# Hybrid S5 and attention backbone on 8 cores: logits, exponential and logarithm of the attention's first stage computed one quarter ahead, with other PSUM banks and another ScalarE order

## The edit

`after(c, tt)` names the quarter that follows. TensorE computes the two logits of the following quarter in the present one, and those of the first quarter ahead of the loop; ScalarE computes Exp and Ln of the following quarter at the start of the present one. ScalarE's order in a quarter becomes: softplus of the next quarter; exponential for QE (e1), first v evacuation; exponential for KE (e2); second v evacuation. The second v pair has bank 6 in both halves, and all state products have bank 7, so in c = 0 the product of step k waits for T of step k - 1 where it waited for that of k - 2. The waits follow the new order. VectorE's order is unchanged.

```diff
--- before.py
+++ after.py
@@ -1482,15 +1482,16 @@
         j = c * NTT + tt - n
         return j // NTT, j % NTT
 
-    def v_bank(c):
-        return 6 if c == 0 else 5
+    def after(c, tt):
+        j = c * NTT + tt + 1
+        return (j // NTT, j % NTT) if j < 2 * NTT else None
 
     def pe_a(l, c):
 
 
-        def logits(d, tt):
-            o = d * 256 + c * 128
-            s_lgm.inc(pe.i.matmul(PS[4][:], wgu[0:16, o:o + 128], GL[0:16, tt * 512:(tt + 1) * 512], start=True, stop=True), l, c, d, tt)
+        def logits(d, cc, tt):
+            o = d * 256 + cc * 128
+            s_lgm.inc(pe.i.matmul(PS[4][:], wgu[0:16, o:o + 128], GL[0:16, tt * 512:(tt + 1) * 512], start=True, stop=True), l, cc, d, tt)
 
         def proj(which, tt, bank):
             wv = pe_w(which, l, c)
@@ -1513,25 +1514,30 @@
                     mm = pe.i.transpose(PSB[5][:, (d * 4 + ni) * 128:(d * 4 + ni + 1) * 128], KE[c][d][:, n * 128:(n + 1) * 128], ident_b[:])
             s_ktm.inc(mm, l, c, tt)
 
-        pe.wait_ge(s_wgu, l)
+        if c == 0:
+            pe.wait_ge(s_wgu, l)
+            pe.wait_ge(s_gle, l, 0)
+            pe.wait_ge(s_la, l, 3, 0)
+            logits(0, 0, 0)
+            pe.wait_ge(s_lga, l, 0, 0, 0, "sp")
+            logits(1, 0, 0)
         for tt in range(NTT):
             j = c * NTT + tt
             qb = (j % 2) * 2
-            pe.wait_ge(s_gle, l, tt)
-            if j == 0:
-                pe.wait_ge(s_la, l, 3, 0)
-            else:
-                p = before(c, tt, 1)
-                pe.wait_ge(s_lga, l, p[0], 1, p[1], "sp")
-            logits(0, tt)
+            nx = after(c, tt)
+            if nx:
+                pe.wait_ge(s_gle, l, nx[1])
+                pe.wait_ge(s_lga, l, c, 1, tt, "sp")
+                logits(0, *nx)
             if j < 2:
                 pe.wait_ge(s_gle, l, qb)
             else:
                 p = before(c, tt, 2)
                 pe.wait_ge(s_lgv, l, p[0], 1, p[1], "QE")
             proj("q", tt, qb)
-            pe.wait_ge(s_lga, l, c, 0, tt, "sp")
-            logits(1, tt)
+            if nx:
+                pe.wait_ge(s_lga, l, nx[0], 0, nx[1], "sp")
+                logits(1, *nx)
             if j < 2:
                 pe.wait_ge(s_gle, l, qb + 1)
             else:
@@ -1543,21 +1549,21 @@
             elif tt == 0:
                 pe.wait_ge(s_kte, l, 0, NTT - 1)
             elif tt == 1:
-                pe.wait_ge(s_qe, l, c, "v", 3)
+                pe.wait_ge(s_qe, l, c, "v", 1)
             else:
                 pe.wait_ge(s_kte, l, c, tt - 2)
             vpair(tt * 4, 5)
             yield
-            if c == 1:
-                pe.wait_ge(s_qe, l, c, "v", tt * 4 + 1)
+            if j == 0:
+                pe.wait_ge(s_la, l, 3, 2)
             elif tt == 0:
-                pe.wait_ge(s_la, l, 3, 2)
+                pe.wait_ge(s_qe, l, 0, "v", NT - 1)
             else:
                 pe.wait_ge(s_qe, l, c, "v", tt * 4 - 1)
-            vpair(tt * 4 + 2, v_bank(c))
+            vpair(tt * 4 + 2, 6)
             yield
             if tt >= 1:
-                pe.wait_ge(s_qe, l, c, "v", tt * 4 + (1 if c == 0 else 3))
+                pe.wait_ge(s_qe, l, c, "v", tt * 4 + 1)
                 ktrans(tt - 1)
             yield
         pe.wait_ge(s_kte, l, c, NTT - 2)
@@ -1565,26 +1571,34 @@
 
     def act_a(l, c):
         a = act.i
-        for tt in range(NTT):
-            j = c * NTT + tt
+
+        def softplus(cc, tt):
+            j = cc * NTT + tt
             ls = LSP[j % 2]
             for d in range(2):
                 if j >= 2:
-                    p = before(c, tt, 2)
+                    p = before(cc, tt, 2)
                     act.wait_ge(s_lgv, l, p[0], d, p[1], "QE")
-                s_lga.inc(act.on(a.activation(ls[d][:], PS[4][:], AF.Exp, bias=nbg[:, d * 2 + c: d * 2 + c + 1], scale=-1.0), s_lgm, l, c, d, tt), l, c, d, tt, "sp")
+                s_lga.inc(act.on(a.activation(ls[d][:], PS[4][:], AF.Exp, bias=nbg[:, d * 2 + cc: d * 2 + cc + 1], scale=-1.0), s_lgm, l, cc, d, tt), l, cc, d, tt, "sp")
             for d in range(2):
-                s_lga.inc(act.on(a.activation(ls[d][:], ls[d][:], AF.Ln, bias=ones_f[:, 0:1], scale=1.0), s_lga, l, c, d, tt, "sp"), l, c, d, tt, "ln")
+                s_lga.inc(act.on(a.activation(ls[d][:], ls[d][:], AF.Ln, bias=ones_f[:, 0:1], scale=1.0), s_lga, l, cc, d, tt, "sp"), l, cc, d, tt, "ln")
+
+        if c == 0:
+            softplus(0, 0)
+        for tt in range(NTT):
+            ls = LSP[(c * NTT + tt) % 2]
+            if after(c, tt):
+                softplus(*after(c, tt))
             yield
-            s_qe.inc(act.on(a.copy(VT[c][:, tt * 1024:tt * 1024 + 512], PS[5][:]), s_qm, l, c, "v", tt * 4 + 1), l, c, "v", tt * 4 + 1)
-            yield
-            s_qe.inc(act.on(a.copy(VT[c][:, tt * 1024 + 512:(tt + 1) * 1024], PS[v_bank(c)][:]), s_qm, l, c, "v", tt * 4 + 3), l, c, "v", tt * 4 + 3)
             for d in range(2):
                 s_lga.inc(act.on(a.activation(ls[d][:], CS[d][:], AF.Exp, bias=lnq[:, 0:1], scale=-1.0 / 16.0), s_lgv, l, c, d, tt, "cs"), l, c, d, tt, "e1")
+            s_qe.inc(act.on(a.copy(VT[c][:, tt * 1024:tt * 1024 + 512], PS[5][:]), s_qm, l, c, "v", tt * 4 + 1), l, c, "v", tt * 4 + 1)
             yield
             for d in range(2):
                 act.wait_ge(s_lga, l, c, d, tt, "e1")
                 s_lga.inc(act.on(a.activation(CS[d][:], CS[d][:], AF.Exp, scale=1.0 / 16.0), s_lgv, l, c, d, tt, "tot"), l, c, d, tt, "e2")
+            yield
+            s_qe.inc(act.on(a.copy(VT[c][:, tt * 1024 + 512:(tt + 1) * 1024], PS[6][:]), s_qm, l, c, "v", tt * 4 + 3), l, c, "v", tt * 4 + 3)
             yield
         for d in range(2):
             s_lga.inc(a.activation(EBL[c][d][:], TOT[c][d][:], AF.Exp, scale=-1.0 / 16.0), l, c, d, "ebl")
@@ -1627,20 +1641,12 @@
         ktevac(NTT - 1)
 
 
-    def st_bank(c, k):
-        return 6 + k % 2 if c == 0 else 7
-
     def pe_st(l, c, k):
-        b = st_bank(c, k)
-        if c == 0:
-            if k == 0:
-                pe.wait_ge(s_qe, l, 0, "v", NT - 1)
-            elif k == 1:
-                pe.wait_ge(s_la, l, 3, 3)
-                if (l, k) == (0, 1):
-                    pe.wait_ge(s_modr, 1)
-            else:
-                pe.wait_ge(s_sv, l, c, "T", k - 2, 1)
+        b = 7
+        if (c, k) == (0, 0):
+            pe.wait_ge(s_la, l, 3, 3)
+            if l == 0:
+                pe.wait_ge(s_modr, 1)
         elif k == 0:
             pe.wait_ge(s_sv, l, 0, "T", NT - 1, 1)
         else:
@@ -1664,7 +1670,7 @@
         dve.wait_ge(s_sm, l, c, k)
         for d in range(2):
             n = k if d == 0 else NT - 1 - k
-            ps = PS[st_bank(c, k)][:, d * 128:(d + 1) * 128]
+            ps = PS[7][:, d * 128:(d + 1) * 128]
             Tc, Tn = TS[d * 2 + k % 2], TS[d * 2 + (k + 1) % 2]
             pv = n - 1 if d == 0 else n + 1
             if k >= 2:
@@ -1733,7 +1739,7 @@
             pe.wait_ge(s_oa, l, c, *ITEMS[i], "sq")
             if c == 0:
                 if i == 0:
-                    pe.wait_ge(s_sv, l, 0, "T", NT - 1, 1)
+                    pe.wait_ge(s_qe, l, 1, "v", NT - 1)
                 else:
                     pe.wait_ge(s_oa, l, c, *ITEMS[i - 1], "ln")
             elif i == 0:
```

## What the kernel has to compute

```python
def trunk_layer(x, cond, p, ...):
    h = rmsnorm(x, p['norm_g']) * (1.0 + scale) + shift
    proj = h @ p['w_in']
    u_a, gate_a, q, k, v, gate_b, g_low, m_a, m_b = split(proj)
    y_a = s5_branch(u_a, ...) * silu(gate_a)
    y_b, gla_s = gla_branch(q, k, v, g_low, p, gla0)
    ...

def gla_branch(q, k, v, g_low, p, s0):            # both directions d
    logits = g_low @ p['gla_wg_up'][d] + p['gla_bg'][d]
    g = log_sigmoid(logits) / 16                  # -log(1 + exp(-logits)) / 16
    b = cumsum(g) within a chunk
    o_intra = ((q * exp(b)) @ (k * exp(-b)).T masked) @ v
    u_chunk = (k * exp(b_last - b)).T @ v
    s_next  = exp(b_last) * s + u_chunk           # state from chunk to chunk
    o_inter = (q * exp(b)) @ s
    return rmsnorm(o_f + o_b), final states
```

## Where the time went without the edit

| | |
|---|---|
| median of 3 runs | 1443.79 us (1439.62 to 1446.38) |
| the profiled execution | 1444.26 us, span of its slowest core 1443.2 us |
| spans of the 8 cores | 1427.8 to 1443.2 us |
| busy: TensorE, VectorE, ScalarE | 79%, 65%, 46% of the span |
| mean granted TensorE clock | 0.858 on the slowest core |
| w_mod blocks, issue to landing | 13.2 us (512 KB, 16 issues) |

### Its profile

One profiled execution on the slowest core, in us unless ns is written; L12 is line 12 of the kernel. 1 busy time (PEld: TensorE's weight loads), 2 busy tenths in 40 slices (PEclk: granted clock), 3 DMA queues, 4 the chain that ended last, 5 costly groups with the idle time before them and its releaser, 6 DMA issues.

```text
span 1443.2 us, 21284 instructions; the slowest of 8 cores (1427.8 to 1443.2 us)
## 1 busy us (share of the span) xinstructions
PE 1143.6 (79%) x7648; PEld 631.8 (44%) x7648; DVE 937.7 (65%) x1402; ACT 668.6 (46%) x1150; POOL 120.1 (8%) x175
## 2 busy tenths in 40 slices
PE   0335899858878676899979698997986678999995
PEld 0214754334544453444434375444443455444442
DVE  5878689935445578889557755993554566345456
ACT  2357663635446553233226546373656564122242
POOL 2800000000210002000000000000000000000000
PEclk9766899969978555999989899998998655999998
DMA  9995639652971022366974956933120310469114
GB/s 177 197 134 146 143 83 149 100 111 23 132 95 27 23 57 37 67 93 94 213 126 133 185 171 135 86 74 81 26 30 15 56 45 10 65 122 199 15 59 175
DMA packets 181398, 141.09 MB, mean 98 GB/s; under 512 B 53744, under 2 KB 154672, under 8 KB 180272
## 3 DMA queue, kind: packets, MB, share of 16 engines
q1 hardware_dynamic: 94736, 98.74, 28.3%
q0 software_dynamic: 86560, 41.00, 25.1%
HBM read 136.96 MB, written 43.75 MB: 125 GB/s over the span
## 4 chain that ended last, share of the span: by engine, by line
PE 49%; DVE 27%; ACT 11%; issue 7%; DMA 5%; DVEq 0%; SPq 0%; ACTq 0%; POOL 0%; POOLq 0%
PE ps L1925 9%; PE ps L1998 7%; PE ps L1927 6%; PE ps L1505 4%; PE ps L1498 3%; DVE T L1284 3%; DVE T L1286 3%; PE ps L1194 3%; PE ps L1440 2%; DMA mb<-w_mod 2%; PE ps L1142 2%; DVE T L1285 2%; ACT hT L857 2%; PE ps L838 1%; DVE E L1292 1%
## 5 line engine op out<-in xcount | busy, mean ns | idle before, releaser
L1925 PE MATMUL ps<-hT,wbf 128*128 128x512 bf16 x768 | 182.3, 380 | 8.3 <-DVE tAb L1968 5.1
L1947 ACT ACTIVATE sg<-ps 128x512 f32<-128x512 f32 x96 | 57.4, 598 | 180.6 <-PE ps L1927 177.7
L1998 PE MATMUL ps<-mg,wbf 128*128 128x512 bf16 x512 | 115.5, 388 | 7.8 <-DVE mg L1969 7.8
L1925 PEld LDWEIGHTS ps<-hT,wbf 128*128 128x128 bf16 x768 | 73.6, 98 | 98.5 <-issue 14.9
L1362 PE MATMUL ps<-hT,wbf 128*128 128x512 bf16 x512 | 111.9, 379 | 0.0
L534 POOL DMA_DIRECT2D wbf<-w_in x42 | 37.0, 884 | 792.4 <-PE ps L1927 257.5
L1968 DVE TENSOR_TENSOR tAb<-sg,ps 128x512 f32<-128x512 f32 x64 | 43.9, 686 | 61.8 <-ACT sg L1947 60.9
L1998 PEld LDWEIGHTS ps<-mg,wbf 128*128 128x128 bf16 x512 | 50.9, 100 | 71.4 <-issue 13.6
L1194 PE MATMUL ps<-wbf,hT 128*128 128x256 bf16 x512 | 64.2, 288 | 18.0 <-ACT hT L2053 9.8
L1498 PE MATMUL ps<-hT,wbf 128*128 128x512 bf16 x256 | 78.1, 460 | 0.0
L1611 DVE TENSOR_TENSOR_SCAN CS<-maskc,LSP 128x512 f32<-128x512 bf16 x32 | 37.5, 1212 | 60.8 <-ACT LSP L1577 60.8
(11 more groups left out here) (271 smaller groups left out, 2234.7 us busy)
## 6 DMA issues: line engine op xcount, KB each, us to landing
wbf<-w_in POOLq DMA_DIRECT2D x32, 512.0 KB, 10.2
xt<-x SPq DMA_DIRECT2D x4, 2048.0 KB, 39.7
tb_bt<-stg SPq DMA_DIRECT2D x32, 256.0 KB, 3.2
Bt<-tb_bt SPq DMA_DIRECT2D x8, 1024.0 KB, 10.5
GT<-tb_gt SPq DMA_DIRECT2D x16, 512.0 KB, 7.2
mb<-w_mod POOLq DMA_DIRECT2D x16, 512.0 KB, 13.2
xo<-x SPq DMA_DIRECT2D x4, 2048.0 KB, 21.0
xs_scr<-xo SPq DMA_DIRECT2D x4, 2048.0 KB, 11.8
```

Of the source, the lines that this page charges most:

```text
L1925: pe.i.matmul(b1[:], wm[:, kt, oc2 * 128:(oc2 + 1) * 128], hTs(kt, tt * 512, 512), start=(kt == 0), stop=(kt == 7))
L1947: s_ma.inc(act.i.activation(SG[q % 2][:], PS[(q % 2) * 2][:], AF.Sigmoid), l, part, b, oc2, tt)
L1998: mm = pe.i.matmul(PS[q % 6][:], wv[oc // 2][:, kt, (oc % 2) * 128:(oc % 2 + 1) * 128], mg[:, kt * T + tt * 512: kt * T + (tt + 1) * 512], ...
```

## Measured

The kernel now needs 2.9% less time.

The changed kernel takes 1404.97 us (median of 4 runs, 1401.63 to 1405.33), the kernel before 1445.09 us in the same comparison: a ratio of 0.971, 95% interval 0.969 to 0.974, 40 us faster. Predicted were 1420 us, between 1409 and 1433. Executions in which one or both dies ran with a lower clock are left out: three of five with ScalarE's order alone, one of five of the changed kernel with ScalarE's old order, and two of seven of the kernel before that was timed beside the experiments.

A forecast was written before the change was run, and what follows sets the result against it. The prediction took the order of waits, with no engine full, to bound the half c = 1. Gains of 24 + 3 - 2 = 25 us, less 1 to 2 at the seams, gave 1420 us, 8 times in 10 between 1409 and 1433.

The forecast's parts named there:

- The wait: End of a c = 1 quarter: QE's exponential follows the second v evacuation, then QE and T; TensorE's state product waits for T.
- 3 us a quarter for the half c = 1: Interleaved second half of the stage: each of eight quarters falls from 15.7 to 12.5 us, 24 us in all.
- A quarter of the changed kernel: Half c = 1: TensorE limits at about 11 us, plus roughly 1 us at the last state product; estimate 12.5 us.
- A quarter of the kernel before: Half c = 1: one quarter read from the profile, 459.44 to 475.10 us, 15.7 us, bounded by the order of waits.
- The softplus a quarter ahead: Takes next quarter's logits, exp and log out of the c = 1 chain; in c = 0, layer 1, saves 1.02 us in three quarters.
- The prologue: First half of layer 1: holds the first q projection back until both exponentials are done, about 3 us lost.
- The half c = 0 of layer 1: First half of layer 1: waits before second logits and last transposes shrink, the prologue costs about 3 us; net 3 us gained.
- In layer 0 the half: First half of layer 0: 16 w_mod blocks set its pace, the prologue frees the first buffer 3 us later; net 2 us lost.
- seams between stages: At the seams: 1 to 2 us taken off the summed gain of 25 us.
- The rival: One bank for all state products adds 2 us more than the order saves per c = 1 quarter: 1462 us; slower by over 0.5%: 0.04.

## Afterwards

### Why the direction was right and the size too small

**The cause of the outcome is ScalarE's order.** Moving the exponential that QE needs ahead of the two evacuations of v, and the second evacuation behind the exponential for KE, does it alone: with no other edit the kernel took 1398.0 and 1407.4 us, against 1405.0 us for the whole change and 1445.1 us before. From the first logits to the first score product, the two layers together take 185.2 us with that edit, 191.2 us with the whole change, 229.6 us before (medians over the cores). With the whole change but the old ScalarE order, the kernel took 1464.4 us. Which of the two moves gives how much was not tried.

**The wait was named rightly.** The prediction saw that near the end of a quarter the exponential waits in ScalarE's queue behind the evacuation of the second v pair, that QE and the state update T follow on VectorE, and that TensorE's next state product waits for T. In the kernel before, the scan's output was ready at 437.8 us and its exponential began at 441.6. With the order changed alone, no wait for T is left before the last state product of a quarter, where it was 1.75 us; with the banks changed too, the waits for T in a quarter are 0.9 and 0.7 us. What went wrong is how much that wait was worth, and what other parts were credited with.

**The step that failed most: 3 us a quarter for the half c = 1.** 24 us were forecast for its eight quarters (two layers, four quarters each) and 40.2 us measured (from 64.7 and 66.6 us to 46.2 and 45.0 us). Two terms were mis-sized:

- A quarter of the changed kernel was put at 12.5 us. It takes 11.4 us on average (91.1 us over eight), 8.9 us less in all. The forecast put TensorE's work at about 11 us and a wait at about 1 us. Its own terms at full speed (two projections and two v pairs at 1.9 us, two logits of 0.38, transposes of 0.61, four state products of 0.30) add up to 10.2 us, and 10.2 and 1 to 11.2, not 12.5. Measured were 9.9 us of busy time and 1.5 us of idle time a quarter; a quarter wholly at full speed had 9.6 us of work and a wait of 1.4 us.
- A quarter of the kernel before was put at 15.7 us. With the end of the half, where the last transposes wait 3.9 us for KET, eight quarters took 131.3 us, 16.4 each: 5.7 us more. The remaining 1.6 us is rounding, 3 us for 3.2.

**Clock and idle time.** From the first state product to the first score product of layer 1, nearly the whole half c = 1, the kernel before spends 59.96 us, TensorE busy for 41.0 at a granted clock of 0.85. With order and banks changed and the softplus left in place it is 41.9 us, busy for 34.3 at a clock of 1.00. So of 18.1 us, 11.3 are waits taken away and 6.7 are the same matmuls at full speed. The wait for KET at the end of the half, which the 15.7 us of one quarter don't hold, is 3.5 us of the 11.3 (from 3.9 to 0.4 us). In the quarter that the prediction read the clock weighs more: it takes 15.7 us (busy 12.6, idle 3.0, clock 0.80), and a quarter with the order alone changed takes 11.9 (busy 9.4, idle 2.5, clock 1.00).

**The softplus a quarter ahead was credited and brings nothing.** The prediction named it first among the causes, and credited it with the wait before the second logits of a quarter in the half c = 0 (1.02 us in three quarters). With it undone the kernel took 1402.3 us against 1405.0: no difference that these runs can tell apart. The waits before the second logits, 1.46, 1.01 and 1.02 us in layer 1 before, are gone with ScalarE's order alone: there both exponentials had stood behind the second evacuation and so ahead of the next softplus. The order alone brings the part from the first logits to the first state product of layer 1 from 47.9 to 40.4 us; the whole change, with the softplus ahead, reaches only 44.2. By the parts of the stage the softplus ahead loses: it shortens the part from the first state product to the first score product by 2.4 us in layer 0 and 1.3 us in layer 1, and lengthens the part from the first logits to the first state product by 5.7 and 3.8 us.

**The prologue was seen and under-sized.** Holding the first q projection back until both logits of the first quarter are through their exponentials was put at 3 us; in layer 1 that projection starts 4.4 us after the first logits where it was 0.3 us, and then takes 3.48 us where it took 1.90: 5.7 us together. In those 4.4 us ScalarE loads its function table for 1.28 us before the two exponentials; in the kernel before the q projection ran meanwhile. The half c = 0 of layer 1 still gained 1.7 us (3 were forecast), as the waits before the second logits went and the one for KET at its end is 1.13 us where it was 4.17. In layer 0 the half lost 3.7 us (2 were forecast). With the first q and k projections put back between the logits, the part up to the first state product fell from 67.1 to 62.4 us in layer 0 and from 44.2 to 41.1 us in layer 1. So 3.1 us of a prologue's cost show without the w_mod blocks. The 1.6 us more in layer 0 are less than the 5.6 and 5.8 us by which the cores of these two kernels differ there, and that the later release of the w_mod buffers causes them was argued in the prediction and not tried by itself. The 1 to 2 us put down for seams between stages don't show: outside the four halves the slowest core became 0.8 us faster.

**The rival was real, but bound to the old order.** One bank for all state products, so that each needs the T just before it, does cost: with the banks alone changed (those of the state products and of the second v pair) the kernel took 1466.1 us, 21 us more than before, and a quarter ended with waits for T of 3.24 and 2.07 us. The prediction had named 1462 us as the strongest way to the other side. Under the new order T is early enough, and the new banks gain 1.2 us in each half c = 1 instead (41.7 and 41.9 us with order and banks, 42.9 and 43.1 with order alone). Over both halves and layers nothing of that is left: 185.4 and 185.2 us.

### What to carry to other kernels

In a queue that runs in order, look for an instruction whose input has long been ready and that stands behind one which waits for another engine; here another order on an engine busy for 46% of the time was worth some 40 us of 1445. Price a wait together with what follows it: time at the lower clock was 6.7 of 18.1 us in one stretch, and 3.2 of 3.8 us in one quarter. When a change has several parts, time each one alone before crediting them, since here one gave everything, one nothing, and one cost 21 us without the first and nothing with it.

### What the runs showed of the hardware

TensorE's granted clock followed the pauses. In the kernel before, a wait of 3.00 us for T came before a stretch at half speed, 1.2 GHz (timeline, TensorE; then windows of the q projection, columns as before):

```profile
428.83 0.42 PE L1654 MATMUL ps<-VT,KET 128*64 128x128 bf16 x4 [3.00 <-DVE Tst L1680]
...
429.72 3.59 PE L1498 MATMUL ps<-hT,wbf 128*128 128x512 bf16 x8
```

```profile
429.00:434.00 5.00, 4.92 (x15) 1.34 (x13) 2.32 (x6) 3.10 (x8) 0.00 (x0) 0.50 0.09 26
```

With ScalarE's order and the banks changed and the softplus left in place, the longest wait of TensorE from the first state product to the first score product of layer 1 was 1.22 us, and the clock there was 1.00, 2.4 GHz. The pauses need not all go for that: with the order changed alone a quarter with pauses of 1.06 and 1.24 us, 2.5 us idle in all, stayed at 1.00, where a quarter of the kernel before with pauses of 0.54, 0.65 and 1.75 us, 3.0 us idle in all, had 0.80. What makes the difference was not tried. The Trainium skill, "TensorE: Matmul & The Clock Gate", section "What's actually happening", puts it so: "the default state is throttled, and activity releases the throttle". The stretch at half speed behind the wait of 3.00 us and the one that stayed at 1.00 agree with it.
